# Modulation products moved from the RWKV preparation into the slots of the RWKV scan

## The chip, the cores and the metric

The kernel runs on one core of one Trainium2 chip. The time is that of one execution on the device, in microseconds (us); the kernel before has 4573.69 us as the median of three runs. Engine names: PE is TensorE, PEld its weight loads, DVE VectorE, ACT ScalarE, POOL GpSimd, SP SyncE, which here issues transfers only.

## The reference

Two layers of a trunk (an RWKV-7 mixer beside a gated DeltaNet, then an mLSTM; each followed by a gated ConvFFN) run for 128 context and 1024 latent tokens of width 1024. What matters here is the adaLN modulation, from which each layer takes shift, scale and gate before and after its mixer and its FFN:

```python
def adaln(cond, w, b):
    m = jax.nn.silu(cond) @ w + b
    return jnp.split(m[:, None, :], N_MOD, axis=-1)
...
sh1, sc1, g1, sh2, sc2, g2 = adaln(cond, P['ada_w'][layer], P['ada_b'][layer])
h = rms_norm(x, P['norm1_g'][layer]) * (1.0 + sc1) + sh1
...
x = x + g1 * y
```

`ada_w` is 2 x 1024 x 6144 in fp32, 48 MB. There are two vectors `cond` (context and latent), so the products are a matrix of 1024 x 12288 times two columns: little arithmetic and much weight. Only the first 2048 columns (shift and scale of the first norm) are needed before the first projection; all others are first used after the even layer's mixer.

## The kernel before

The program is a row of phases with a barrier of all engines between them. The ones that matter:

- **Setup and adaLN phase** (`setup_phase`, `adaln_phase`): the first 2048 columns, 8 units of 256. A unit is `product` (L296: for each of 8 slices of 128 rows, `cond` 128x2 is the stationary operand and 256 weight columns stream past it, into two rows of a bank), `copy` by ACT (L302), `turn` by PE (L309: the two rows of 256 become columns). Beside them ACT squares x (L390), DVE adds the squares (L398), PE sums over partitions (L405, L408), ACT makes the norm factor (L415, L417).
- **RWKV preparation** (`rwkv_prep_phase`): four iterations, one per pair of heads. ACT, DVE and PE pass data of 128x1152 to and fro: `lora` (L1197, L1201), gates, the norm (L1211), the decays (ACT `decays`, L1251 to L1255: `em`, `e_in`, `e_ex`, `e_inv`), the rows (DVE, L1332 to L1337), `rk`, then PE's `bonus` product (L1222) and DVE's `bonus_c` and `bonus_l` (L1351, L1352). Between them PE does `ada_step`s: ten units of 256 modulation columns per iteration, 40 in all, weights by transfers of 1 MB on SP's queue (L1168); ACT copies their rows (`ada_copies`), DVE takes the columns (L1356) at the end of an iteration.
- **RWKV scan** (`rwkv_scan_phase`): 18 slots, each the next chunk of 64 tokens in both directions for 8 heads, and a last one that drains. A slot computes the new chunk's `products` (L1755), `first` (L1729), the transposes `bk_tokens` (L1739) and `v_tokens` (L1764), then five levels of a blockwise inverse: `block_w` (L1462), `block_x` (transposes, L1478), `block_dy` (L1496), with ACT copying the transposed blocks (L1555) and DVE the rest. Two parts of other work per level stand `beside` them: for the old chunk `update`, `out_carried`, `out_own` (L1815, L1826, L1838), for the new one `rhs_carried`, `rhs_own` (L1782, L1793). Orders are written out by hand per engine; semaphores count steps. All 8 accumulator banks are in use: `ps` has 2 x 3, `pq` 2; `ps[:, g, 2]` are the two banks that take transposes and `first`.

SP loads a slot's rows (`un`, L1687, 512 KB twice, and `vv`) once the old chunk's `out_carried` is done in the slot before, then stores `yt` (L1705).

## Time and profile before

| what | us |
|---|---|
| median of 3 runs | 4573.69 (4571.16 to 4576.46) |
| span of the profiled execution, which lies among them | 4575.0 |
| adaLN phase | 52.5 to 96.25 |
| RWKV preparation | 516 to 801.3 |
| RWKV scan | 890 to 1486 |

The profile is of one execution. Times in its rows are from the span's start; an idle time in square brackets is that before the first instruction of a row, with what ended it. "issue" is a wait for nothing that the profile shows. The phases above are cut where the first instruction of a phase, or of the next, starts.

### The profile page before, as it was taken

Reading aid. Unit: us, or ns where it says so; the run is one execution under the profiler, and the core shown is the slowest. Engines: PE = TensorE matmul, PEld = TensorE weight load, DVE = VectorE, ACT = ScalarE, POOL = GpSimd, SP = SyncE. Lnnn points to the kernel's source line nnn. Section 1 sums busy time; section 2 is a strip of 40 time slices with the busy share of each in tenths; the row PEclk is TensorE's granted clock in tenths of the full one; section 3 lists DMA queues with packets and bytes.
Section 4 is the critical chain, followed back from the end, with each engine's and each line's share of the span. In section 5 each row is a group of like instructions: output and inputs, shape, how many; then the busy total and the mean of one; then the engine's idle time right before and its main releaser. Section 6 shows DMA issues by size and latency. Waiting matters only on the chain. (4 is left out here: it accounts for less than half of the span.)

```text
span 4575.0 us, 85777 instructions
## 1 busy us (share of the span) xinstructions
PE 3925.4 (86%) x34537; PEld 3566.9 (78%) x34537; DVE 2177.4 (48%) x3748; ACT 1019.5 (22%) x1709; POOL 881.1 (19%) x708
## 2 busy tenths in 40 slices
PE   5999888377777788589999999899397789999998
PEld 3999533266666677389999999799275789999998
DVE  2433455443333454647464556400366556556555
ACT  3100243422222343412010001201144122001001
POOL 2222000000000431111222222122023202222221
PEclk8999899698898799799999999999698899999999
DMA  3222476412121221411111111222032111111111
GB/s 137 83 93 88 150 262 239 155 44 58 44 58 36 84 90 42 159 32 40 43 36 47 41 42 32 64 88 79 29 98 84 57 33 37 50 39 37 46 44 64
DMA packets 418842, 341.24 MB, mean 75 GB/s; under 512 B 62340, under 2 KB 398397, under 8 KB 416029
## 3 DMA queue, kind: packets, MB, share of 16 engines
q1 hardware_dynamic: 407137, 268.20, 19.4%
q0 software_dynamic: 10304, 60.98, 3.3%
q10 hardware_dynamic: 1152, 8.39, 0.5%
q8 instruction: 200, 3.28, 0.3%
q14 instruction: 49, 0.40, 0.0%
HBM read 261.01 MB, written 76.48 MB: 74 GB/s over the span
## 5 line engine op out<-in xcount | busy, mean ns | idle before, releaser
L91 POOL TENSOR_TENSOR ffn_w_lower<-ffn_w,ffn_w_upper 128x1024 fp32r<-128x1024 f32 x164 | 393.1, 2397 | 1361.2 <-DVE ffn_w_upper L86 1361.2
L931 DVE SCALAR_TENSOR_TENSOR rstd<-u_tile,ffn_taps,rstd 128x945 f32<-128x945 f32 (+3 forms) x440 | 490.3, 1114 | 85.5 <-ACT rstd L878 71.5
L99 PE MATMUL ffn_ps<-HU,ffn_w_upper 128*128 128x384 f32 x2112 | 482.0, 336 | 28.9 <-DVE ffn_w_lower L91 25.9
L99 PE MATMUL ffn_ps<-HL,ffn_w_upper 128*128 128x384 f32 x2112 | 481.1, 335 | 0.0
L99 PE MATMUL ffn_ps<-HU,ffn_w_lower 128*128 128x384 f32 x2112 | 480.7, 335 | 0.0
L99 PEld LDWEIGHTS ffn_ps<-HU,ffn_w_upper 128*128 128x128 f32 x2112 | 377.4, 189 | 31.6 <-issue 29.0
L99 PEld LDWEIGHTS ffn_ps<-HL,ffn_w_upper 128*128 128x128 f32 x2112 | 378.0, 189 | 0.0
L99 PEld LDWEIGHTS ffn_ps<-HU,ffn_w_lower 128*128 128x128 f32 x2112 | 377.8, 188 | 0.0
L99 PE MATMUL ffn_out_ps<-g_upper,ffn_w_upper 128*128 128x384 f32 x1056 | 355.7, 337 | 22.9 <-DVE g_lower L91 14.4
L99 PE MATMUL ffn_out_ps<-g_lower,ffn_w_upper 128*128 128x384 f32 x1056 | 354.6, 336 | 0.0
L99 PE MATMUL ffn_out_ps<-g_upper,ffn_w_lower 128*128 128x384 f32 x1056 | 354.5, 336 | 0.0
L99 PE MATMUL in_ps<-HU,in_w_upper 128*128 128x384 f32 x1320 | 301.5, 336 | 29.2 <-DVE in_w_lower L91 26.8
L965 DVE SCALAR_TENSOR_TENSOR XT<-ffn_out_ps,tile_gate,XT 128x384 f32 (+3 forms) x320 | 157.9, 516 | 329.5 <-PE ffn_out_ps L99 328.2
L99 PE MATMUL in_ps<-HL,in_w_upper 128*128 128x384 f32 x1320 | 301.0, 335 | 0.0
L99 PE MATMUL in_ps<-HU,in_w_lower 128*128 128x384 f32 x1320 | 300.5, 335 | 0.0
L99 PEld LDWEIGHTS in_ps<-HU,in_w_upper 128*128 128x128 f32 x1320 | 235.8, 189 | 30.8 <-issue 28.1
L86 DVE CAST in_w_upper<-in_w 128x1024 fp32r<-128x1024 f32 x55 | 38.1, 693 | 450.6 <-PE in_ps L99 450.6
L99 PEld LDWEIGHTS in_ps<-HL,in_w_upper 128*128 128x128 f32 x1320 | 236.4, 189 | 0.0
L99 PEld LDWEIGHTS in_ps<-HU,in_w_lower 128*128 128x128 f32 x1320 | 236.1, 188 | 0.0
L874 ACT ACTIVATE u_tile<-ffn_ps 128x1152 f32<-128x1152 f32 x44 | 50.1, 1138 | 833.3 <-PE ffn_ps L99 833.3
L91 POOL TENSOR_TENSOR in_w_lower<-in_w,in_w_upper 128x1024 fp32r<-128x1024 f32 x51 | 122.0, 2391 | 534.8 <-DVE in_w_upper L86 534.8
L99 PEld LDWEIGHTS ffn_out_ps<-g_upper,ffn_w_upper 128*128 128x128 f32 x1056 | 199.7, 189 | 25.5 <-issue 15.1
(460 smaller groups left out, 6352.3 us busy)
## 6 DMA issues: line engine op xcount, KB each, us to landing
ffn_w<-in_ffn_w_in_dram SPq DMA_DIRECT2D x88, 512.0 KB
ada_w<-in_ada_w_dram SPq DMA_DIRECT2D x40, 1024.0 KB, 5.3
rwkv_units<-unit_rows POOLq DMA_DIRECT2D x8, 2304.0 KB, 9.3
un<-rwkv_units SPq DMA_DIRECT2D x36, 512.0 KB, 3.5
z_even<-z_tile POOLq DMA_DIRECT2D x31, 576.0 KB, 3.1
in_w<-in_ab_w_in_dram SPq DMA_DIRECT2D x31, 512.0 KB
gun<-gdn_units SPq DMA_DIRECT2D x72, 192.0 KB, 3.6
z_odd<-z_tile POOLq DMA_DIRECT2D x24, 576.0 KB, 4.8
```

The source lines that it names most:

```text
L86: return eng.tensor_copy(out.bitcast(F32R), x)
L91: return eng.tensor_tensor(out.bitcast(F32R), x, up, ALU.subtract)
L99: mm = pe.matmul(o, w(a).bitcast(F32R), r.bitcast(F32R), start=(first and n == 0), stop=(last and n == 2))
L874: act.activation(thirds(u[:]), whole(ps[:, 0]), ACT.Copy).then_inc(s["u_ok"], 1)
L931: dve.scalar_tensor_tensor(out=o, in0=i, scalar=tp[:, t:t + 1], in1=o, op0=ALU.mult, op1=ALU.add).then_inc(s["conv"] if n < NCONV else s[" ...
L965: dve.scalar_tensor_tensor(out=o, in0=po[:, n % 2, x - x0:y - x0], scalar=gt[:, h, cond:cond + 1], in1=o, op0=ALU.mult, op1=ALU.add).then_ ...
```

## The change

The 40 units of 256 columns leave the preparation, with their transfers, copies and the final sums (`adaln_finish`). They come back as 20 units of 512 columns in the scan, one in each of the 18 slots and two in the drain. The accumulator bank is won by using `ps[:, 0, 2]` alone for transposes (`turned_ps`): `first` goes to `pq`, `bk_tokens` is done in two halves with a copy between, and the blocks of both groups are copied by one instruction of 128x512 in place of two of 128x256. `ps[:, 1, 2]` is the unit's bank (`mod_ps`). `cond` is widened with zeros to 32 columns, and the 8 slices go to four column quarters of PE's array, two slices each; `turn` sums the quarters with a constant of ones (`quarters`). The units of the adaLN phase get the same form. The weights (2 MB per slot) lie in `HT`, which the scan leaves idle.

```diff
         for c in range(KD):
-            mm = pe.matmul(self.prod[self.part(k), 0:ADA_U], self.K["cond"][:, c, :], w(c), start=(c == 0), stop=(c == KD - 1))
+            q = c % 4 * 32
+            mm = pe.matmul(self.ps[q:q + 32, k, 0:ADA_U], self.K["cond"][:, c, :], w(c), start=(c < 4), stop=(c >= KD - 4))
         mm.then_inc(self.made[k], 1)
...
-        act.activation(self.rows[0:2, k, :], self.prod[self.part(k), 0:ADA_U], ACT.Copy).then_inc(self.out[k], 1)
+        act.activation(self.rows[:, k, :], self.ps[:, k, 0:ADA_U], ACT.Copy).then_inc(self.out[k], 1)
...
-            c = 2 * (i * (ADA_U // P) + m)
-            mm = pe.matmul(self.cols[:, c:c + 2], self.rows[0:2, k, m * P:m * P + P], self.K["ident"][0:2, 0:2],
-                           start=True, stop=True)
+            c = ADA_U + 2 * (i // 2 * (ADA_U // P) + m)
+            mm = pe.matmul(self.ps[:, k, c:c + 2], self.rows[:, k, m * P:m * P + P], self.K["quarters"][:], start=True, stop=True)
...
-                    def ada_step(it, i):
-
-                        if i < ADA_N:
-                            n = half * it + i // 2
-                            pe.wait_ge(s[f"ada_in{i % 2}"], 16 * n + 16)
-                            ada.product(pe, i % 2, lambda c: aw[:, i % 2, c, :], n)
-                        if i:
-                            if i == 1:
-                                pe.wait_ge(s["ada_cols"], it)
-                            ada.turn(pe, (i - 1) % 2, half * it + (i - 1) // 2, i - 1)
...
                             lora(0)
-                            ada_step(it, 0)
                             ac.wait(pe, "sg_l0", it)
                             for b, (x, y) in banks():
                                 mm = pe.matmul(ps[:, 0, b, 0:y - x], K["ones64"][:], gx[:, x:y], start=True, stop=True)
                             pe_.did(mm, "norm")
-                            ada_step(it, 1)
-                            ada_step(it, 2)
                             ac.wait(pe, "log_l", it)
                             lora(1)
-                            for i in range(3, ADA_N + 1):
-                                ada_step(it, i)
...
-    ac.wait(pe, f"{q}X{level - 1}")
+    ac.wait(pe, f"{B['taken'](q)}X{level - 1}")
...
+        turned_ps, mod_ps = ps[:, 0, 2], ps[:, 1, 2]
+        idle = K["HT"][:].rearrange("p k t -> p (k t)")
+        mw = idle[:, 0:2 * KD * MOD_U].rearrange("p (b k c) -> p b k c", b=2, k=KD)
+        mrows = idle[:, 2 * KD * MOD_U:(2 * KD + 1) * MOD_U]
+        mod = K["mod"][:].rearrange("p l g k n -> p (l g k n)")
+        m_src = A["ada_w"].rearrange("l (k p) (n c) -> l n p k c", p=P, c=MOD_U)
+        B = {"Y": Y, "W": W, "Xc": Xc, "x": lambda g: turned_ps[:, g * 256:g * 256 + 256], "taken": lambda q: q // 2 * 2, "diag": lambda q, r, h, d: NA[HALF[r], q, h, r, d, 0, :]}
...
+                    def mod_load(it, k, layer):
+
+                        src = m_src[layer, 2 * it + (k + (MOD_HEAD if layer == 0 else MOD_HEAD - MOD_LAYER))]
+                        early(sp, src)
+                        if not isinstance(it, int) or it:
+                            n = 2 * it + (k - 1)
+                            sp.lower_val(n) if not isinstance(n, int) else None
+                            sp.wait_ge(s["mod_made"], n)
+                        sp.dma_start(mw[:, k], src).then_inc(s[f"mod_in{k}"], 16)
...
+                    def turns(it, layer):
+                        for k in range(2):
+                            turn((it, 2 * k), (it + 1, 2 * k))
+                            mod_load(it + 1, k, layer)
...
+                    split = (MOD_LAYER - MOD_HEAD) // 2
+                    with sp.Fori(1, split - 1) as it:
+                        turns(it, 0)
+                    with sp.Fori(split - 1, NCH - 1) as it:
+                        turns(it, 1)
+                    for k in range(2):
+                        mod_load(NCH, k, 1)
+                        turn((NCH - 1, 2 * k), None)
...
-                            ac.wait(pe, f"{b[1] + 1}X5", b[0])
+                            pac.wait(pe, f"{b[1]}R", b[0])
...
-                            mm = pe.matmul(ps[HALF[r], h, 2, o:o + 64], u[:, 0, :], u[:, 2 + r, :], start=True, stop=True)
+                            mm = pe.matmul(pq[HALF[r], h, o:o + 64], u[:, 0, :], u[:, 2 + r, :], start=True, stop=True)
...
-                    def bk_tokens(step):
+                    def bk_tokens(step, g):
                         it, a = step
-                        dv.wait(pe, f"{a}Z1", it)
+                        b = previous(step)
+                        if g:
+                            ac.wait(pe, f"{a}bk0", it)
+                        elif b is not None:
+                            ac.wait(pe, f"{b[1]}X5", b[0])
                         settle(pe, B)
...
+                    def mod_product(step, half):
+                        it, a = step
+                        if half == 0:
+                            pe.wait_ge(s[f"mod_in{a // 2}"], it * 16 + 16)
+                            pe.wait_ge(s["mod_out"], 2 * it + a // 2)
+                            settle(pe, B)
+                        for c in range(4 * half, 4 * half + 4):
+                            x = slice(c % 4 * 32, c % 4 * 32 + 32)
+                            mm = pe.matmul(mod_ps[x, :], K["cond"][:, c, :], mw[:, a // 2, c, :], start=half == 0, stop=half == 1)
+                        if half:
+                            mm.then_inc(s["mod_made"], 1)
+
+                    def mod_turn(step):
+                        it, a = step
+                        pe.wait_ge(s["mod_rows"], 2 * it + (a // 2 + 1))
+                        settle(pe, B)
+                        for m in range(MOD_U // P):
+                            mm = pe.matmul(mod_ps[:, 2 * m:2 * m + 2], mrows[:, m * P:m * P + P], K["quarters"][:], start=True, stop=True)
+                        mm.then_inc(s["mod_turned"], 1)
...
-                            for stage in (update, out_carried, out_own):
+                            for stage, n in ((update, 0), (out_carried, 1), (out_own, None)):
                                 for g in range(2):
                                     stage(old, g)
+                                if n is not None:
+                                    mod_product((NCH, 2 * n), 0)
+                                    mod_product((NCH, 2 * n), 1)
+                                    mod_turn((NCH, 2 * n))
                             return
                         products(new, 0)
+                        bk_tokens(new, 0)
                         first(new)
                         products(new, 1)
-                        bk_tokens(new)
+                        bk_tokens(new, 1)
                         if old is not None:
+                            dv.wait(pe, f"{a}Z1", it)
                             solve(old)
                         v_tokens(new)
...
                             each(block_x, l)
+                            if l in (2, 3):
+                                mod_product(new, l - 2)
+                            if l == 5:
+                                mod_turn(new)
                             beside(l, 0)
                             each(block_dy, l)
                             beside(l, 1)
...
-                                for g in range(2):
-                                    block_act(act, ps, inverse_steps(it), K, B, a + g, g, l)
+                                pe_.wait(act, f"{a + 1}x{l - 1}", it)
+                                ac.did(act.activation(Xc[:].rearrange("p g l t -> p (g l t)"), turned_ps, ACT.Copy), f"{a}X{l - 1}")
+
+                        def mod_rows(step):
+                            n = 2 * step[0] + step[1] // 2
+                            act.wait_ge(s["mod_made"], n + 1)
+                            act.wait_ge(s["mod_turned"], n)
+                            act.activation(mrows, mod_ps, ACT.Copy).then_inc(s["mod_rows"], 1)
...
                                    f"{a}v{r}")
                         levels(1, 2, 3)
                         if old is not None:
                             out()
+                        mod_rows(new)
                         levels(4, 5)
...
+                    def mod_take(step):
+                        n = 2 * step[0] + step[1] // 2
+                        dve.wait_ge(s["mod_turned"], n + 1)
+                        dve.tensor_copy(mod[:, bass.ds(n * 8 + 8 * MOD_HEAD, 8)], mod_ps[:, 0:8]).then_inc(s["mod_out"], 1)
...
                                         block_dve(dve, ps, st, K, B, a + g, g, l)
+                                    if l == 5:
+                                        mod_take(new)
...
+                        if new is None:
+                            for k in range(2):
+                                mod_take((NCH, 2 * k))
                     slots(nc, dve, slot)
+                    dve.wait_ge(s["mod_out"], 2 * NCH + 2)
+                    adaln_finish(chain(dve, s["dve_chain"]), dve, K, (ADA_HEAD // P, 96), [(0, 1), (1, 0), (1, 1)])
```

PE's order in an iteration of the preparation; `ada_prod` and `ada_cols` are the units' banks, `prep_ps` the phase's own. Before:

```order
L1201 MATMUL prep_ps<-ad,w_a_up 128x512 x2
L1186 ISA
L296 MATMUL ada_prod<-ada_w,cond 2x256 x8
L1077 ISA
L1211 MATMUL prep_ps<-HT,ones_66 128x128
L1211 MATMUL prep_ps<-HT,ones_66 128x512 x2
L296 MATMUL ada_prod<-ada_w,cond 2x256 x8
L306 REGISTER_ALU
L309 MATMUL ada_cols<-ident,ada_rows 128x2 x2
```

And of the change, the whole of an iteration after its first `lora`:

```order
L1170 MATMUL prep_ps<-ad,w_a_up 128x512 x2
L1084 ISA
L1179 MATMUL prep_ps<-HT,ones_67 128x128
L1179 MATMUL prep_ps<-HT,ones_67 128x512 x2
L1084 REGISTER_ALU
L1166 MATMUL prep_ps<-rstd,w_a_up 128x128
L1166 MATMUL prep_ps<-rstd,w_a_up 128x512 x2
L1170 MATMUL prep_ps<-ad,w_a_up 128x128
L1170 MATMUL prep_ps<-ad,w_a_up 128x512 x2
L1084 REGISTER_ALU x2
L1186 MATMUL prep_ps<-HT,ones_67 128x128
L1186 MATMUL prep_ps<-HT,ones_67 128x512 x2
```

Only the phase's own products are left on PE: the norm (L1211 before, L1179 now) and the bonus (L1222, L1186) follow their inputs with no unit ahead of them.

PE's order at the start of a slot in the scan's loop, from `products` to `v_tokens`. Before:

```order
L1755 MATMUL scan_ps<-un 128x128 x8
L1077 REGISTER_ALU
L1729 MATMUL scan_ps<-un 64x64 x16
L1755 MATMUL scan_ps<-un 128x128 x8
L1077 ISA
L1739 MATMUL scan_ps<-ident,un 128x128 x8
L1077 REGISTER_ALU
L1805 MATMUL post_ps<-Rb,X 64x64 x16
L1077 ISA
L1764 MATMUL scan_ps<-ident,vv 128x128 x4
```

And of the change:

```order
L1752 MATMUL scan_ps<-un 128x128 x8
L1084 REGISTER_ALU
L1716 MATMUL scan_ps<-ident,un 128x128 x4
L1084 REGISTER_ALU
L1703 MATMUL post_ps<-un 64x64 x16
L1752 MATMUL scan_ps<-un 128x128 x8
L1084 ISA
L1716 MATMUL scan_ps<-ident,un 128x128 x4
L1084 ISA
L1802 MATMUL post_ps<-Rb,X 64x64 x16
L1084 REGISTER_ALU
L1761 MATMUL scan_ps<-ident,vv 128x128 x4
```

Half of the transposes (L1739, now L1716) moved ahead of `first`, which now writes `post_ps`; the number of products is the same.

PE's order in the second level of a slot, from the transposes on. Before:

```order
L1478 MATMUL scan_ps<-ident,Y 128x128 x4
L1077 REGISTER_ALU
L1826 MATMUL post_ps<-un,S_scaled 64x64 x8
L1077 REGISTER_ALU x2
L1496 MATMUL scan_ps<-W,Xc 64x64 x8
```

And of the change (`HT` holds the unit's weights here):

```order
L1427 MATMUL scan_ps<-ident,Y 128x128 x4
L1723 ISA
L1724 REGISTER_ALU
L1728 MATMUL scan_ps<-HT,cond 32x512 x4
L1823 MATMUL post_ps<-un,S_scaled 64x64 x8
L1084 REGISTER_ALU x2
L1445 MATMUL scan_ps<-W,Xc 64x64 x8
```

Four products of 512 columns stand between the transposes and the work beside them; the third level has four more, the fifth the four of `mod_turn`.

## Rows read from the trace of the kernel before

**Rows 1.** Stretches adaLN, preparation, scan: length, busy PE, PEld, DVE, ACT, POOL; clock, DMA, GB/s.
```profile
52.50:96.25 43.75, 38.61 (x172) 16.94 (x172) 9.38 (x13) 16.39 (x20) 0.00 (x0) 0.89 0.00 0
516.00:801.30 285.30, 239.30 (x944) 100.10 (x944) 147.36 (x146) 104.24 (x141) 6.58 (x12) 0.88 0.73 253
890.00:1486.00 596.00, 438.43 (x11520) 378.12 (x11520) 223.24 (x525) 157.34 (x360) 43.06 (x74) 0.89 0.19 50
```

**Rows 2.** Timeline, adaLN phase: start, duration, engine, line, count, idle before.
```profile
61.90 2.21 ACT L390 ACTIVATE squares<-XT 128x1152 f32<-128x1152 f32 x2
...
66.11 3.62 PE L296 MATMUL ada_prod<-ada_head_w,cond 128*2 128x256 f32 x16
...
84.46 2.10 PE L408 MATMUL square_sums<-squares,ones 128*128 128x384 f32 x6
...
90.03 1.14 PE L309 MATMUL ada_cols<-ident,ada_rows 2*128 2x2 f32 x8
90.14 0.38 ACT L302 ACTIVATE ada_rows<-ada_prod 2x256 f32<-2x256 f32 x1 [7.77 <-PE ada_prod L296]
...
94.36 1.16 ACT L417 ACTIVATE rstd<-rstd 128x1152 f32<-128x1152 f32 x1
```

**Rows 3.** Waits of DVE in the preparation: us in total, times, longest.
```profile
DVE HT L1351 <- PE prep_ps L1222: 44.9, 4, 11.8
DVE HT L1297 <- ACT HT L1244: 41.6, 8, 8.8
DVE unit_rows L1332 <- ACT unit_rows L1254: 32.2, 4, 8.8
...
DVE HT L1341 <- ACT HT L1263: 5.0, 4, 2.0
```

**Rows 4.** Timeline, end of the preparation: ACT's `decays`, DVE's `adaln_finish`.
```profile
774.20 0.23 ACT L1251 ACTIVATE EM<-half_end 128x18 f32 x1
...
775.37 1.15 ACT L1254 ACTIVATE unit_rows<-HT 128x1152 f32<-128x1152 f32 x1
...
795.67 0.52 DVE L323 TENSOR_TENSOR mod<-mod,PT 128x80 f32<-128x80 f32 x2
...
798.48 0.17 DVE L329 TENSOR_TENSOR gain<-gain,PT 128x8 f32<-128x8 f32 x1
```

**Rows 5.** Stretches with a lora, a bonus, and the drain's `out_carried`; columns as in rows 1.
```profile
526.40:530.40 4.00, 3.94 (x6) 1.92 (x7) 0.78 (x1) 2.44 (x2) 0.00 (x0) 0.50 1.03 400
592.80:595.00 2.20, 2.20 (x7) 0.92 (x7) 0.00 (x0) 0.00 (x0) 0.00 (x0) 1.00 1.08 353
...
1477.00:1479.00 2.00, 1.97 (x32) 1.80 (x32) 0.00 (x0) 0.00 (x0) 1.01 (x1) 0.50 0.00 0
```

**Rows 6.** Timeline of PE in a slot of the scan.
```profile
1190.23 0.69 PE L1462 MATMUL scan_ps<-Y,NA 64*64 64x64 f32 x32
1192.26 0.66 PE L1478 MATMUL scan_ps<-ident,Y 128*128 128x128 f32 x4 [1.33 <-ACT uv_tok L1925]
1192.84 0.69 PE L1815 MATMUL post_ps<-uv_tok,bk_tok 128*64 128x64 f32 x16
...
1204.21 0.71 PE L1462 MATMUL scan_ps<-Y,NA 64*64 64x64 f32 x25 [2.43 <-issue]
```

**Rows 7.** Timeline of ACT in the same slot.
```profile
1195.88 0.66 ACT L1555 ACTIVATE Xc<-scan_ps 128x256 f32<-128x256 f32 x2 [2.49 <-PE scan_ps L1478]
...
1201.64 0.60 ACT L1902 ACTIVATE yt<-post_ps 128x512 f32<-128x512 f32 x1 [1.59 <-PE post_ps L1838]
```

**Rows 8.** Waits of PE in the scan: largest and smallest of nine on issue.
```profile
PE scan_ps L1496 <- issue: 21.7, 13, 2.6
...
PE post_ps L1782 <- issue: 3.1, 3, 1.3
```

**Rows 9.** Transfers from 500 to 1490 us: the instruction queue, and issues to landing.
```profile
q8 instruction: 108, 1.77, 0.7%
...
ada_w<-in_ada_w_dram SPq DMA_DIRECT2D x40, 1024.0 KB, 5.3
```

More of the change, by code:

```diff
@@ L173, in _ @@
                     pool.nop().then_inc(s["consts"], 1)
+                    for q in range(4):
+                        x = slice(q * 32, q * 32 + 32)
+                        link(pool.tensor_copy(K["quarters"][x, :], K["ident"][x, q * 32:q * 32 + 2]))
                     link(pool.memset(K["ones"][:], 1.0))
@@ L372, in _ @@
                         dve.wait_ge(ada.turned[k], units // 2)
-                    link(dve.tensor_copy(flat[:, 0:2 * ADA_HEAD // P], cols[:, 0:2 * ADA_HEAD // P]))
+                    link(ada.take(dve, flat[:, 0:2 * ADA_HEAD // P], units))
                     adaln_finish(link, dve, K, (0, ADA_HEAD // P), [(0, 0)])
@@ L1232, in _ @@
                             it = 2 * j + k
-                            def ada_copies(a, b):
-                                for i in range(a, b):
-                                    ada.copy(act, i % 2, half * it + i // 2)
                             def gates(d):
@@ L1352, in _ @@
                             dv.did(dve.tensor_tensor(ks[:, CTX:T], v[:, CTX:T], lat(ps[:, 0]), ALU.mult), "bonus_l")
-                            for p in range(2):
-                                dve.wait_ge(ada.turned[p], half * it + half)
-                            n_cols = 2 * ADA_N * ADA_U // P
-                            dve.tensor_copy(flat[:, bass.ds(n_cols * it + 2 * ADA_HEAD // P, n_cols)],
-                                            cols[:, 0:n_cols]).then_inc(s["ada_cols"], 1)
-                    dve.wait_ge(s["ada_cols"], ADA_ITS)
-                    adaln_finish(chain(dve, s["dve_chain"]), dve, K, (ADA_HEAD // P, 96), [(0, 1), (1, 0), (1, 1)])
                 @block.gpsimd
@@ L1644, in rwkv_scan_phase @@
                 prs = (a, a + 1)
-                pre_pe += [f"{a}a", f"{a}y0", f"{a + 1}a", f"{a}bk", f"{a}v"]
-                pre_act += [f"{a}bk0", f"{a}bk1", f"{a}v0", f"{a}v1"]
-                for lst, kind in ((pre_pe, "pe"), (pre_dve, "dve"), (pre_act, "act")):
+                pre_pe += [f"{a}a", f"{a}bk0", f"{a}y0", f"{a + 1}a", f"{a}bk1", f"{a}v"]
+                pre_act += [f"{a}bk0", f"{a}bk1", f"{a}v0", f"{a}v1"] + [f"{a}X{l}" for l in range(NL - 1)]
+                for lst, kind in ((pre_pe, "pe"), (pre_dve, "dve")):
                     lst += block_order(kind, prs, False)
@@ L1913, in slot @@
                             solved()
+                            for k in range(2):
+                                mod_rows((NCH, 2 * k))
                             out()
@@ L1933, in slot @@
                                                scale=-1.0), f"{a}R")
-                        for g in range(2):
-                            q = a + g
-                            pe_.wait(act, f"{q}x{NL - 2}", it)
-                            ac.did(act.activation(X[:, q].rearrange("p l t -> p (l t)"), ps[:, g, 2, 0:256], ACT.Copy),
-                                   f"{q}X{NL - 2}")
+                        pe_.wait(act, f"{a + 1}x{NL - 2}", it)
+                        ac.did(act.activation(X[:, a:a + 2].rearrange("p q l t -> p (q l t)"), turned_ps, ACT.Copy), f"{a}X{NL - 2}")
                     slots(nc, act, slot)
```

113 lines of the change are left out of this document (41 added, 72 removed).

## The prediction

> **What bounds the kernel now.** I read the busy time by stage first [rows 1]. In the adaLN phase and in the preparation PE is busy for 38.6 of 43.75 us and 239 of 285.3, while no other engine comes past 52%: both wait for the modulation's products. In the scan PE is busy for 438 of 596 us at a mean granted clock of 0.89, DVE for 223, ACT for 157: PE is also what a slot of the scan has least of. So the change takes work from PE in two stages and gives it back to PE in a third, and what decides is how much cheaper it comes back. Then I read DVE's waits in the preparation [rows 3], which say what its iterations lose, and the timeline of one slot of the scan [rows 6, 7], which gives the price of a product there.
>
> **AdaLN phase: about 16 us less.** A unit's 16 passes of 256 columns take 3.62 us at full clock, one after another, 0.226 a pass [rows 2]. In four column quarters they could run four at a time, 0.9 us, or 1.8 at the lower of the two clock levels (1.2 in place of 2.4 GHz). Then ACT sets the pace. From the start at 52.5: first product 1.8; four times a copy (0.38) and two squares (2.21), 10.4; the last add 1.4; two sums over partitions of six passes each, the second 2.10, so 4.2 (8 at half clock); a last product and copy 1.3 to 2.2. From the end of the last copy (90.52) to the end of the norm factor (95.52) the rows have 5.0, which stays. The sum is 76.5 to 81.3 in place of 95.5: 14 to 19 less, and I take 16.
>
> **Preparation: about 51 us less.** The path of an iteration runs through DVE, so I go through DVE's waits [rows 3].
> - For `e_ex` (L1332): 32.2 us in four. ACT starts `decays` late, since the copy of a product stands ahead of it. Without units `decays` starts when DVE is done, and from `em` to the end of `e_ex` it takes 774.20 to 776.52, 2.3 us [rows 4]. With 0.1 for the hand-over four are 9.6: 22.6 less.
> - For the bonus (L1351): 44.9 us; PE has five units in front of it. Alone, its six passes take 2.2 us at full clock [rows 5]. But PE will have stood still through the whole second half of DVE's work, and in the lora that follows such a pause, with the same columns, six passes fill 4.0 us at 0.50 of the clock. Four times 4.3 are 17.2: 27.7 less (35 less if the clock stays up).
> - For `rinv` (L1341): 5.0 us, gone, since the norm no longer waits behind a unit.
> - For the gates (L1297): 41.6 us in eight. PE is now at the lower clock for every first lora; the longest wait, 8.8, is of that kind. I add 4.
>
> 22.6 + 27.7 + 5.0 - 4 = 51. Bounds: 45 (every product on the path at half clock) to 60. `adaln_finish`, 795.67 to 798.65 on DVE, moves to the end of the scan [rows 4]. It costs nothing at either place: here the store of the bonus keeps the phase open until 801.3 [rows 1], there `out_own`, `yt` and its store do; without that cover it would be 3.0.
>
> **Slots of the scan: about 2.8 us more, 18 times.** A product of a unit is now 16 passes of 512 columns, 0.45 us each after the row above, 7.2 in line. What do column tiles give? With 64 columns a pass would be 0.057 in line; 16 on two halves (L1815) take 0.69 from the first start to the last end, and 32 on four 64x64 quarters (L1462) the same [rows 6]. Less the length of the last pass (about 0.2), these are 1.8 and 3.7 at a time. I take four at a time for the four quarters: 1.8, and 0.1 for the changes of form. The row nearest to `mod_turn` is L309, eight passes in 1.14 [rows 2]. The copy of both groups' blocks takes 0.60 (as L1902) in place of 0.66 for two, but starts only when both are there [rows 7]. That shows where no product stands behind the transposes (levels 1 and 4): 0.25. Together 1.9 + 1.14 + 0.25 = 3.3.
>
> All of it stands on PE in levels where PE has hardly a gap but those marked "issue": nine groups from 21.7 to 3.1, 100 us in sum, 5.6 a slot [rows 8]. Such a wait comes when PE has worked off its queue and nothing new is there; the one before 1204.21 took 2.43 [rows 6]. Long passes in the queue carry PE over a part of it. How much the trace doesn't show: from nothing to some 2 us a slot. I take 0.5, since the waits lie at a few places and the units at three others. So 2.8 a slot, 50 in all. Bounds: 1.2 (22 in all) with 2 us covered; 4.9 (88) with two passes at a time and nothing covered.
>
> At no price: ACT's copy `mod_rows` (0.6; ACT stands idle for three quarters of the scan), DVE's `mod_take` (behind the fifth level's W, ahead of Y, which waits for a later product anyway), the halves of `bk_tokens` (the same eight transposes: ACT's row of copies starts 0.6 earlier, but half of the transposes pushes `first` and all behind it back by as much, so the 1.33 before the first level's transposes stays [rows 6]). The 2 MB per slot: 1 MB landed in 5.3 us [rows 9], so I reckon with 10. They are issued behind `yt`'s store, needed most of a slot later, and landed before the next chunk's rows queue behind them on SP.
>
> **Drain: 10 us more.** Two units in series, with PE at 0.50 of its clock there (32 passes in 1.97 us) [rows 5]. Each is a product of 1.9 to 3.6, a copy of 0.6, a turn of 1.14, hand-overs of 0.3: 4 to 5.6. Two, less 0.9 for a wait for DVE that they cover, are 7 to 10.5; I take 10.
>
> **Sum.** -16 - 51 + 50 + 10 = -7, on the profiled execution's 4575.0: 4568. The median of the runs shown is 1.3 lower, so I say 4567, a hair on the good side of no change.
>
> **A rule against it.** Row 1192.84 starts 0.08 before the transposes ahead of it have ended, so the row shows a change of form that costs about 0.1 [rows 6]. The Trainium skill, "TensorEngine Tiling (Array Packing)", section Key Properties, says that a change of tiling mode drains TensorE. By it each of a slot's four new changes would cost up to the length of a last pass, 0.2; that is 14 in all against the 4 in my sum, and the total would be 4577. The same page's table of speedups gives up to 4 for 32 columns, as I take it.
>
> **Rivals.**
> - *The issue waits swallow the units* (0.22). For it: 5.6 us a slot of such waits. Against: they lie where the units don't. At 1.2 a slot: -16 - 51 + 22 + 10 = -35, 4539.
> - *The quarters run two at a time* (0.15). For it: with all 128 rows in use the trace shows only two at a time [rows 6]. Against: four of 64x64 do run together. 1.8 more a slot: 4567 + 32 = 4599, slower.
> - *The issue waits grow* (0.16). PE's instructions come in over a transfer queue of their own, 108 packets in 1.77 MB [rows 9], 16 KB each. The scan's code grows by some 3%, and for a third of every slot 2 MB now pass the same 16 DMA engines. If every slot gets half of one more such wait of 2.43, that is 22: 4589, slower; it decides from 0.9 us a slot. The Trainium skill, "Runtime: NRT & Kernel Launch", section Instruction fetch mechanics, says that code is fetched in blocks of 16 KiB while the block before runs, mostly hidden. The trace agrees on the size and not on the hiding.
> - *The preparation doesn't get shorter by that much* (0.06): ACT and DVE keep half of the waits among themselves. 25 less gained: 4592.
>
> **How the numbers follow.** My forecast (0.41) has its own range from 4555 to 4577, with 2.3 to 3.4 a slot; about half of it lies below the bound of 0.2% (9 us), which is what a measurement of this kernel can tell from no change. Faster: 0.22 + 0.20 = 0.42. Same: 0.21 and a little of the rivals that end just above, 0.24. Slower: 0.34. The range of 4535 to 4605 takes in the rivals and leaves out the ends, where two of them meet or the products run in line (+97).
>
> **What will show it.** AdaLN phase of 25 to 29 us; iterations of the preparation about 13 us shorter, with waits for L1351 near 4.3 and for `e_ex` near 2.4; in the scan 16 passes of a unit in 1.8 us, and slots longer by 2.3 to 3.4. It would be wrong if the passes of a unit start one after another, if PE waits for the unit's weights, or if the sum of issue waits in the scan leaves 80 to 120.

## The result, and the profile after

| | us |
|---|---|
| predicted | 4567 (4535 to 4605), "a hair on the good side of no change" |
| before, median of 18 runs on the same chip | 4575.60 (4564.24 to 4583.72) |
| after, median of 18 runs | 4585.14 (4574.61 to 4595.68) |
| ratio | 1.0022, 95% interval 1.0013 to 1.0032 |
| span of the profiled execution | 4582.4, before 4575.0 |

The change makes the kernel 0.2% slower; I had forecast 0.15% faster. The stretches of the kernel after, columns as in [rows 1]: adaLN phase, preparation, RWKV scan (to the first instruction of the GDN scan), GDN scan (to the first of the phase behind).

```profile
52.25:84.10 31.85, 26.78 (x172) 14.73 (x172) 9.38 (x13) 16.55 (x20) 0.00 (x0) 0.61 0.00 1
504.95:738.20 233.25, 89.17 (x144) 35.98 (x144) 143.68 (x128) 90.13 (x101) 6.40 (x12) 0.54 0.32 129
828.10:1485.90 657.80, 512.09 (x12000) 417.97 (x12000) 228.65 (x559) 160.12 (x272) 43.18 (x74) 0.87 0.35 110
1485.90:1844.50 358.60, 284.62 (x4948) 252.91 (x4948) 172.30 (x539) 126.22 (x379) 120.36 (x142) 0.90 0.23 70
```

Two stretches of the kernel before with the same ends, since those of [rows 1] are rounded a little:

```profile
890.50:1485.90 595.40, 438.43 (x11520) 378.12 (x11520) 223.11 (x525) 157.34 (x360) 43.06 (x74) 0.89 0.19 50
1485.90:1832.70 346.80, 283.02 (x4948) 252.90 (x4948) 171.82 (x539) 126.63 (x379) 120.13 (x142) 0.91 0.24 73
```

So the adaLN phase is 11.9 shorter (16 forecast), the preparation 52.0 (51), the scan with its drain 62.4 longer (60), and the GDN scan, of whose code the change rewrites nothing that runs, 11.8 longer. With what lies between these stages (1.5 more) and behind them (4.4 less) that is the 7.4 between the two profiled executions, where I had forecast -7. On these rows I was nearly right and one unexpected term, the GDN scan, tipped it. The experiments show that the scan's agreement is luck, and leave the GDN scan's 11.8 open.

DVE's waits in the preparation after, which answer to [rows 3]: the bonus, the gates, `e_ex`.

```profile
DVE HT L1253 <- ACT HT L1204: 41.1, 8, 8.8
DVE HT L1307 <- PE prep_ps L1186: 16.9, 4, 4.4
...
DVE unit_rows L1288 <- ACT unit_rows L1214: 15.1, 4, 3.8
```

The timeline of PE in one slot after, which answers to [rows 6], and SP's row for the transfer that runs beside its second half:

```profile
1111.81 0.66 PE L1716 MATMUL scan_ps<-ident,un 128*128 128x128 f32 x4
...
1119.44 0.66 PE L1427 MATMUL scan_ps<-ident,Y 128*128 128x128 f32 x4
1120.03 1.07 PE L1728 MATMUL scan_ps<-HT,cond 128*32 128x512 f32 x8
...
1134.89 0.27 PE L1411 MATMUL scan_ps<-Y,NA 64*64 64x64 f32 x1 [1.85 <-issue]
...
1141.66 1.16 PE L1752 MATMUL scan_ps<-un 64*128 64x128 f32 x16 [1.29 <-issue]
1144.60 1.08 PE L1716 MATMUL scan_ps<-ident,un 128*128 128x128 f32 x4 [1.78 <-issue]
```

```profile
1129.43 0.40 SPq L1670 DMA_DIRECT2D HT<-in_ada_w_dram  x1
```

Half of a product, 8 passes of 512 columns, takes 1.07 (3.6 if they ran in line), so four passes run at a time. The transposes (L1716) take 0.66 in this slot and 1.08 in the next, behind two waits marked "issue". Such waits, the transfer that passes beside them, and the clock are what the experiments are about. All of PE's waits on "issue" in the scan after, 93.3 in sum where the kernel before has 100.1 [rows 8] (the sums named below are made in the same way):

```profile
PE scan_ps L1411 <- issue: 29.4, 15, 3.8
PE scan_ps L1445 <- issue: 24.0, 19, 3.4
...
PE post_ps L1790 <- issue: 12.2, 7, 3.5
PE scan_ps L1716 <- issue: 10.3, 7, 2.0
PE scan_ps L1752 <- issue: 8.8, 5, 5.6
...
PE post_ps L1823 <- issue: 6.9, 11, 1.2
...
PE scan_ps L1427 <- issue: 1.7, 1, 1.7
```

### The profile page after: what moved, and what is told of

It is laid out like the page before. It is cut to its first block and busy times, and to the rows that moved or that the text cites. A ratio compares the mean times of both kernels' runs of the same rounds, so it can differ in the third digit from the quotient of the medians.

```text
span 4582.4 us, 84803 instructions
## 1 busy us (share of the span) xinstructions
PE 3837.3 (84%) x34217; PEld 3540.8 (77%) x34217; DVE 2179.6 (48%) x3765; ACT 1007.9 (22%) x1581; POOL 881.9 (19%) x712
## 5 line engine op out<-in xcount | busy, mean ns | idle before, releaser
L99 PEld LDWEIGHTS ffn_out_ps<-g_upper,ffn_w_upper 128*128 128x128 f32 x1056 | 199.5, 189 | 25.5 <-issue 15.1
```

The costliest lines, as they stand in the source:

```text
L99: mm = pe.matmul(o, w(a).bitcast(F32R), r.bitcast(F32R), start=(first and n == 0), stop=(last and n == 2))
```

## The experiments

"Place" below is the start of the RWKV scan's loop in PE's program, in instructions of 64 bytes behind a multiple of 16 KB (256 instructions), counted in the built program. That code comes in by such blocks shows in the waits: of the 65 issue waits in the scan after, 60 end at the first products behind a multiple of 256 (instructions 3 to 7), and 4 at the first behind the jump back to the loop's start. The kernel before has 145, the changed one 222. In the kernel before, and in those built on it, the waits lie 6 instructions further behind the counted multiples, in `form_banks` and `form_banks_at72` 8, so that their places are better read as that much lower. Dummy matmuls move the place, four instructions each:

```diff
                 def _(pe):
+                    for _ in range(8):
+                        pe.matmul(ps[:, 0, 0, 0:2], K["ident"][:], K["ident"][:, 0:2], start=True, stop=True)
```

Each profile row below is the RWKV scan of its kernel, cut like the rows above and with the same columns, unless said otherwise. A time is the median of the run's executions; the ratio behind it is to the kernel before, run beside it on the same chip, with its 95% interval.

**The GDN scan: four runs, and a theory left open.** My first theory was that unchanged code got slower by sitting at another place. `a_pad8` and `b_pad18` are the diff above in the GDN scan, 8 in the changed kernel, 18 in the one before; `b_pad10` has 10 in the one before:

> The changed kernel with 8 small matmuls (128x2, results overwritten) at the head of PE's program in the GDN scan, whose code is otherwise untouched. They are 32 instructions of PE of 64 bytes each, so all code behind them sits 2 KB further on. The loop of the GDN scan has 2355 instructions of PE (147 KB, counted in the built program). If code comes in by blocks of 16 KB, as the packets of the instruction queue in the trace, the loop lay across 10 blocks before the change, lies across 11 in the changed kernel, and across 10 again here. Theory 'position of the code': the GDN scan goes from 316 back to 303 to 307 us, and the time falls by 9 to 12, to about 4574. Rival 'something that the RWKV scan leaves behind' (buffers at other places, transfers, the clock): the scan stays at 316 and the time at 4585 to 4587, the eight matmuls costing about 1.

> The kernel before with 18 such matmuls at the head of PE's program in the GDN scan: 72 instructions, so that its loop starts at the same place of a 16 KB block as in the changed kernel and lies across 11 blocks in place of 10. No part of the change is made. Theory 'position of the code': the GDN scan goes from 304.6 to 313 to 318 us plus 1 to 2 for the matmuls, and since all code behind is at the place that it has in the changed kernel too (one instruction off), the phases behind the RWKV scan together take about the 3097 of the changed kernel in place of 3090. Time 4581 to 4586. Rival 'something that the RWKV scan leaves behind': 304.6 plus 1 to 2, time 4576 to 4578.

> The kernel before with 10 small matmuls (40 instructions) at the head of PE's program in the GDN scan, whose loop then starts 212 instructions behind a 16 KB bound and ends in the eleventh block. Theory 'position of the code': GDN scan with what lies between it and the next phase 353 to 360 us in place of 346.8, and its issue waits near 20 in place of 12. Rival 'the position is no matter, these are differences from run to run': 346 to 350.

> The changed kernel once more, unaltered. Theory 'position of the code makes the GDN scan longer': GDN scan with what follows to the next phase 354 to 360 us once more, time 8 to 14 above the kernel before. Rival 'from run to run': 346 to 352, time 0 to 8 above. The RWKV scan's own spread is read from it too: 650 to 660.

`a_pad8`: 4572.7, ratio 1.0004 (0.9992 to 1.0016), GDN scan 351.1. `b_pad18`: 4572.5, 1.0007 (0.9994 to 1.0021), 355.3. `b_pad10`: 1.0000 (0.9986 to 1.0014), 350.6. `a_again`, the changed kernel itself: 4582.1, 1.0030 (1.0018 to 1.0041), so the slowdown stands; but its profile has

```profile
826.50:1476.00 649.50, 517.23 (x12000) 423.53 (x12000) 228.58 (x558) 160.12 (x272) 43.26 (x74) 0.86 0.35 111
1476.00:1826.10 350.10, 275.30 (x4948) 245.27 (x4948) 171.61 (x539) 125.73 (x378) 120.29 (x142) 0.94 0.24 72
```

350.1 in the GDN scan with unaltered code, where the first profile had 358.6. This profile is of the fastest of 11 executions, 4568.7. Stretches of one execution differ by some 8 us from run to run, in both scans, and the GDN scan's 11.8 can hardly be told from that. The times don't settle the theory: the 8 dummies bring the changed kernel from 1.0022 and 1.0030 down to 1.0004, as it forecast, while the 18 in the kernel before, which by the same theory should have cost it some 10 us, cost nothing clear.

**One part alone: the quarters.** `form_all` gives the kernel before the new units, in the adaLN phase and in the preparation:

```diff
+            q = c % 4 * 32
+            mm = pe.matmul(self.ps[q:q + 32, k, 0:ADA_U], self.K["cond"][:, c, :], w(c), start=(c < 4), stop=(c >= KD - 4))
...
+                        if i == 0:
+                            pe.wait_ge(s["ada_cols"], it)
```

> One part of the change alone: the product of a unit in four column quarters, its turn with the quarters and the shared bank, in the adaLN phase and in the preparation; the units stay in the preparation, 256 columns each, and the RWKV scan is that of before, at the same place of the code. My theory (the form is what saves in the adaLN phase; in the preparation a unit's 3.6 on PE becomes 1 to 2): adaLN phase 11 to 12 shorter as in the changed kernel; the preparation, whose ACT still copies ahead of the decays and whose bonus still stands behind five units, 20 to 40 shorter, RWKV scan and all behind unchanged. Time 4525 to 4545, below both kernels. Rival (what counts in the preparation is that units are gone from ACT's and PE's order, not what they cost): the preparation gets less than 10 shorter, time 4555 to 4565.

4539.9, ratio 0.9935 (0.9919 to 0.9951): faster than both kernels. Its row for the preparation:

```profile
503.70:768.20 264.50, 201.97 (x944) 97.66 (x944) 146.61 (x146) 104.09 (x141) 6.57 (x12) 0.54 0.78 272
```

so its 40 units cost 31 us over the preparation without units. The scan of the changed kernel, which takes them over, is 54 to 62 longer than before. At these places of the code the gain comes from the form, not from the move.

**The transfers.** `a_load_once` leaves out all but the first two transfers:

```diff
                             turn((it, 2 * k), (it + 1, 2 * k))
-                            mod_load(it + 1, k, layer)
...
-                        mod_load(NCH, k, 1)
...
-                            pe.wait_ge(s[f"mod_in{a // 2}"], it * 16 + 16)
+                            pe.wait_ge(s[f"mod_in{a // 2}"], 16)
```

> The changed kernel with the weights of only the first two units loaded, and all later products made from these (so the later modulation is not the reference's): 18 transfers of 2 MB, beside the slots, are left out. Nothing else of the scan changes; eight small matmuls at the head of the GDN scan as in the run before. Theory 'the transfers are hidden': RWKV scan 648 to 658, as in the changed kernel. Rival 'the 2 MB hold up the code's own queue and the chunk's rows' (my rival 3): 10 to 40 us shorter, 615 to 645, with the sum of issue waits on PE down by as much.

Its scan:

```profile
825.60:1439.00 613.40, 498.28 (x12000) 403.60 (x12000) 227.98 (x558) 160.12 (x272) 42.86 (x72) 0.90 0.20 56
```

4529.4, ratio 0.9906 (0.9890 to 0.9923), 43 under `a_pad8`, which has the same 8 dummies ahead of its GDN scan. The same products, with the loop's start at the same place, take 36 to 44 us less without the transfers. PE's issue waits fall from 93.3 (first profile after) or 79.8 (second) to 63.1, and the granted clock rises from 0.87 or 0.86 to 0.90. My rival of growing issue waits had one half of this: the issue waits make 17 to 30 us of the difference, and PE's busy time, 498.28 in place of 512.09 or 517.23, the rest. `a_banks` takes the units out altogether, and `a_loads_only` puts the transfers back alone:

```diff
-                            mod_load(it + 1, k, layer)
...
-                            if l in (2, 3):
-                                mod_product(new, l - 2)
-                            if l == 5:
-                                mod_turn(new)
...
-                        mod_rows(new)
...
-                                        mod_take(new)
```

> The changed kernel without any modulation in the RWKV scan (no transfers, products, copies, turns, so the later modulation is set to zero and not the reference's); what is left of the change there is the order of the banks: one bank for all transposes, the two halves of the BK transposes, one copy of both groups' blocks, y0 in the other pair of banks. Theory 'the units are the price, the order of the banks costs 0.25 a slot': RWKV scan 592 to 604. Rival 'one bank for all transposes makes PE and ACT wait for each other': 610 to 630, so that the units themselves cost only half of what the slots lose.

> The kernel with the change's order of banks alone (584 us in the RWKV scan), and with the transfers of the units' weights put back, 2 MB beside each slot behind the store of yt, but nothing that uses them (no products, turns, copies; the later modulation is set to zero and not the reference's). Theory 'the transfers hold up the code of PE': what leaving them out gave back, 38 to 44 us, comes as a loss here, since PE waits for code with or without products: RWKV scan 610 to 632, issue waits 20 to 40 above the 85 of the kernel without transfers. Rival 'transfers only cost together with the products' (PE late by the products, buffers free later): scan below 600.

`a_banks`: 4503.2, ratio 0.9852 (0.9836 to 0.9869); `a_loads_only`: 4540.1, 0.9937 (0.9922 to 0.9952), 37 us more. The scan of `a_banks`:

```profile
826.70:1410.70 584.00, 441.74 (x11520) 375.76 (x11520) 227.60 (x540) 150.13 (x252) 43.24 (x74) 0.90 0.19 51
```

Two of PE's waits in it (total, times, longest):

```profile
PE scan_ps L1411 <- issue: 24.4, 15, 3.0
...
PE scan_ps L1445 <- issue: 17.3, 14, 2.1
```

The scan of `a_loads_only`:

```profile
823.90:1455.00 631.10, 466.12 (x11520) 397.29 (x11520) 228.48 (x539) 150.24 (x252) 43.05 (x74) 0.84 0.36 114
```

The same two waits in `a_loads_only`:

```profile
PE scan_ps L1411 <- issue: 38.1, 19, 3.3
PE scan_ps L1445 <- issue: 27.9, 22, 2.2
```

Nothing reads these weights, PE's code is the same and at the same place, and the scan is 47 us longer. The same 11520 passes keep PE busy for 24 us more, at a lower clock, and PE's issue waits, longer at the same lines, are 109.0 in place of 84.7.

`a_spread` cuts each transfer in four that start a level apart:

```diff
+                        for j in range(4):
+                            if j and beside is not None:
+                                sp.wait_ge(s["pe"], marks[j - 1])
+                            sp.dma_start(mw[:, k, 2 * j:2 * j + 2], part[j]).then_inc(s[f"mod_in{k}"], 16)
```

> The changed kernel with each unit's 2 MB in four transfers of 512 KB, the first behind the store of yt as before, the other three when PE has done the transposes of level 1, 2 and 3 of the slot that runs beside (output is the reference's; eight small matmuls at the head of the GDN scan as before). Theory 'a packet of code stands behind all that is queued on its DMA engine': with at most 512 KB queued a wait behind it is a quarter as long, RWKV scan 615 to 640, time 4535 to 4560. Rival 'code and weights share the engines' bandwidth, however it is cut': each packet of code meets as much traffic as before, scan 648 to 660, time 4570 to 4580.

The rival's forecast holds: 4573.4, ratio 1.0009 (0.9997 to 1.0020), where `a_pad8`, with the same 8 dummies ahead of its GDN scan, has 1.0004; scan 651.4 against 649.5 to 657.8. Spread out, the bytes cost the same. That code and weights share bandwidth is not shown by this: in the scan after, a packet of code takes 1.07 us (median of 35) while other transfers keep more than half of the DMA engines busy, and 1.02 otherwise.

**The products.** `a_half` and, with the loop's start at the place of the changed kernel, `half_at222`:

```diff
-                        for c in range(4 * half, 4 * half + 4):
+                        else:
+                            return
+                        for c in range(4):
```

> The changed kernel with half of each unit's product in the RWKV scan: the four matmuls of the second half (8 of 16 passes of 512 columns, and the place in the third level where they stand) are left out, so the later modulation is not the reference's; copy, turn, transfers and banks stay. Eight small matmuls at the head of the GDN scan keep that scan's loop across 10 blocks. Theory 'the passes themselves are what a slot pays': the row of 8 passes takes 1.06 us, and behind it PE's next loads of weights have a gap of 0.84, so 18 slots and 2 units at the end give back at least 20 x 1.06 = 21 us, and with the gap 38: RWKV scan 615 to 637 in place of 652 to 658. Rival 'a product is partly covered by waits for code': less than 12 back, scan above 640.

> The changed kernel with half of each unit's product left out (later modulation not the reference's), and 12 small matmuls at the head of PE's program in the RWKV scan, so that its loop starts where it does in the changed kernel, at 222. The run with half products at place 174 had given 671 us. Theory 'that run lost by its place what it gained by its work': here 615 to 640, that is 10 to 38 below the 650 to 658 of the changed kernel. Rival 'with the transfers beside it PE waits for code whatever it has to do': 645 to 672.

`a_half`: 4581.0, ratio 1.0017 (1.0007 to 1.0026), scan 670.6. `half_at222`: 4586.9, 1.0027 (1.0016 to 1.0039). The scan of `half_at222`:

```profile
823.80:1489.10 665.30, 525.37 (x11864) 441.23 (x11865) 231.34 (x558) 160.02 (x272) 42.86 (x72) 0.82 0.34 108
```

With half of the products gone nothing is gained, and the mean granted clock is 0.82. That would fit a slot whose length PE's own work doesn't set where the transfers pass. It isn't shown: without these products the loop has 2800 instructions in place of 2832, so the code behind them lies at other places, and what a place can do follows.

**The place of the code.** `form_banks` joins the parts that had paid: quarters in the preparation, and the scan of `a_banks`.

> A version with the parts that paid: column quarters in the adaLN phase and in the preparation, where all units stay, and the new order of the banks in the RWKV scan without units. The whole modulation is computed. From the stages measured: preparation 264, RWKV scan 584, the rest as before; time 31 (quarters) + 11 (banks) under the kernel before: 4522 to 4536 where that takes 4572. Rival 'the 11 us of the banks were the place of the code or a difference from run to run': 4538 to 4545, as with the quarters alone.

Its scan:

```profile
858.40:1483.00 624.60, 457.75 (x11520) 386.55 (x11520) 223.64 (x525) 150.24 (x252) 43.12 (x74) 0.89 0.18 48
```

A miss: 4562.9, ratio 0.9982 (0.9973 to 0.9991), above `form_all`. The scan's code is that of `a_banks`, without transfers, and takes 624.6 in place of 584.0 (this profile is of the slowest of 11 executions, 4577.0). Its place is 152; that of `a_banks` is 72. Dummy matmuls exchange them (to within the 8 instructions named above):

> The kernel with the change's order of banks and no modulation in the RWKV scan (later modulation zero, not the reference's), with 20 small matmuls (80 instructions) at the head of PE's program in the scan: its loop then starts 152 instructions behind a bound of 16 KB, as in the version that keeps the units in the preparation, where the same scan took 625 us, in place of 72, where it took 584. Theory 'the place of the code decides': 612 to 632, issue waits near 110 in place of 85. Rival 'the difference comes from what runs ahead of the scan, or from run to run': 582 to 594.

> The other way round: the version with column quarters in both phases, units in the preparation and the new order of banks, with 44 small matmuls at the head of PE's program in the RWKV scan, so that its loop starts at 72. Theory 'the place of the code decides': RWKV scan 580 to 592 (and 2 to 4 for the matmuls), time 4520 to 4534, where the kernel before takes 4572. Rival 'what runs ahead of the scan': scan 615 to 632, time 4558 to 4570.

The scan of `banks_at152`:

```profile
825.40:1446.90 621.50, 466.12 (x11560) 396.80 (x11560) 229.24 (x540) 150.15 (x252) 43.24 (x74) 0.88 0.18 48
```

And of `form_banks_at72`:

```profile
854.20:1453.20 599.00, 464.80 (x11608) 395.94 (x11608) 224.98 (x525) 150.03 (x252) 43.15 (x74) 0.90 0.18 50
```

At 152 the banks alone rise from 584.0 to 621.5 (4545.2, ratio 0.9927, 0.9899 to 0.9955), their issue waits from 84.7 to 105.0. At 72 `form_banks` falls from 624.6 to 599.0, 44 dummies included (4548.4, 0.9945, 0.9927 to 0.9963), less than I expected. The place is worth 26 to 37 us in these profiles, and 17 and 34 us by the ratios of the times, which don't hang on one execution. Then the changed kernel itself, unaltered but for its place:

> The changed kernel with 26 small matmuls at the head of PE's program in the RWKV scan: its loop starts at 70 in place of 222; its output is the reference's. Theory 'the place of the code decides': the scan leaves its 650 to 658 by more than 10 us; if 70 is as good a place as for the banks alone, 615 to 640, and the time falls below that of the kernel before, to 4535 to 4560. Rival 'place is no matter here': 650 to 662 and 4576 to 4586.

> The changed kernel with 45 small matmuls at the head of PE's program in the RWKV scan (some 3 to 5 us at half clock): the loop starts at 146, a third place; the output is the reference's. Theory 'every place is a draw of its own': RWKV scan anywhere from 630 to 665 and not the mean of the other two; time 4545 to 4590. Rival 'the place that the changed kernel has is an unlucky one': 632 to 645, as at 70, time 4548 to 4562. What the two share: a loop of 2832 instructions touches 12 blocks at all three places, so the count of blocks can't be what decides.

> The changed kernel with only the first two units' weights loaded (later modulation not the reference's), its scan's loop at 70 as in the run before. Theory 'the transfers cost some 40 us by themselves wherever the code lies': 35 to 50 less than the run before in the RWKV scan. Rival 'what looked like the price of the transfers is mostly the place': less than 20 below the run before.

The scan of `after_at70`:

```profile
824.90:1460.90 636.00, 513.87 (x12052) 420.67 (x12052) 228.80 (x559) 160.13 (x272) 43.19 (x74) 0.88 0.36 113
```

Of `after_at146`:

```profile
827.00:1503.20 676.20, 534.30 (x12090) 436.47 (x12090) 230.89 (x558) 160.13 (x272) 43.20 (x74) 0.85 0.34 107
```

And of `load_once_at70`:

```profile
827.00:1449.70 622.70, 511.25 (x12052) 416.82 (x12053) 228.51 (x558) 160.21 (x272) 43.00 (x73) 0.89 0.20 55
```

`after_at70`: 4552.3, ratio 0.9949 (0.9929 to 0.9968). `after_at146`: 4586.3, 1.0025 (1.0012 to 1.0038), its scan above both forecasts. With 222 at 1.0022 and 1.0030, two places of three make the same change slower, and one makes it 0.5% faster. `load_once_at70` (4533.8, 0.9909, 0.9887 to 0.9932) met the rival, less than 20: without the transfers the scan is 13 us shorter there and the kernel 18 (with 8 more dummies ahead of its GDN scan), where it was 36 to 44 in the scan at 222 and 47 beside the banks alone. So what the transfers cost hangs on the place too.

One control turned out differently from the theory. `b_scan11` moves the scan of the kernel before from 145 to 9:

> The kernel before with 30 such matmuls at the head of PE's program in the RWKV scan, 120 instructions: its loop of 2732 instructions then lies across 11 blocks of 16 KB in place of 12, and the GDN scan's still across 10. Theory 'position of the code': each of the scan's 7 turns of the loop saves one wait for code of 2.4 to 3.7 us, 17 to 26 together, less 2 for the matmuls: RWKV scan 571 to 582 in place of 595, time 4552 to 4563. Rival 'something that the RWKV scan leaves behind' says nothing of this kernel; if waits for code don't go by the blocks that a loop touches, the scan is 2 longer at most and the time 4576 to 4579.

Its scan:

```profile
886.30:1478.80 592.50, 449.00 (x11580) 389.36 (x11580) 223.57 (x525) 156.45 (x360) 43.14 (x74) 0.90 0.18 51
```

4561.5, ratio 0.9985 (0.9971 to 0.9998), scan 592.5 against 595.4. The instruction queue during the scan of `b_scan11` (packets, MB, share of the engines):

```profile
q8 instruction: 98, 1.61, 1.1%
```

The same row of the kernel before:

```profile
q8 instruction: 103, 1.69, 1.2%
```

Five packets fewer, and the scan is 2.9 shorter, dummies included, where the theory had 13 to 24; the whole kernel is 0.15% faster. The number of blocks is not what decides, neither here nor between 70, 146 and 222, where the loop lies across 12 blocks each time.

## Why the prediction was wrong, step by step

- **AdaLN phase, -16: mis-sized, measured -11.9.** The phase's mean granted clock is 0.61, near the lower level; before it was 0.89 [rows 1]. By the timeline a product takes 1.93 and a turn 1.01 until the sums, 2.81 from one product to the next without a pause, so PE sets the pace and not ACT's 2.6. My 14 to 19 let ACT set the pace throughout.

```profile
56.80 1.93 PE L299 MATMUL ada_ps<-ada_head_w,cond 128*32 128x256 f32 x16
58.66 1.01 PE L312 MATMUL ada_ps<-quarters,ada_rows 128*128 128x2 f32 x4
59.61 1.93 PE L299 MATMUL ada_ps<-ada_head_w,cond 128*32 128x256 f32 x16
```

- **Preparation, -51: right, measured -52.** The bonus came to 16.9 (17.2 forecast), `rinv` to nothing. `e_ex` fell to 15.1, not 9.6, and the gates didn't grow: 41.1. The two errors cancel.
- **The passes of a unit: right.** Four at a time, 1.07 for half a product. A change of form that drains PE, the rule I weighed, doesn't show: the product of 1120.03 starts 0.07 before the transposes ahead of it end (such ends are modelled). My figure of 4 for these changes is not that of my sum, where they stand with 18 x 0.1 = 1.8, so the rule would have given about 4580.
- **Slots and drain, +60: the sum near (+54 and +62 in two profiles), its terms not.** This is the step that failed: "at no price" for the 2 MB per slot, and 0.5 for what the issue waits cover. The transfers cost 13 to 47 us. Without them, with loops that start at 70 and 72, all 20 units cost 622.7 - 584.0 = 39 with 26 dummies, under 2 us each, where I had 56 (2.54 in each of 18 slots and 10 in the drain); beside the transfers, 636.0 - 631.1 = 5. The loops with units are some 100 instructions longer, so their code lies at other places from the first unit on, and a place alone is worth as much: 39 and 5 are not prices by themselves. But the issue waits move as the rivals have it. They fall where units come in, from 84.7 to 66.7 without transfers and from 109.0 to 76.3 beside them, and they grow with the transfers, from 84.7 to 109.0 and from 66.7 to 76.3. So the waits swallow a part of the units and grow as well. I had taken the two as alternatives, and my test for them, a sum of issue waits outside 80 to 120, could not see them together: it is 93.3, and 79.8 in the second profile. That the sum came near is luck.
- **The GDN scan: no term.** Of the 14 us between forecast and measurement on the profiled executions 11.8 stand there, 4.1 in the adaLN phase and 2.4 in the scan, less 4 elsewhere. Why the GDN scan took longer stays open.
- **The place of the code: no term at all.** Between 70, 146 and 222 the scan takes 636.0, 676.2 and 649.5 to 657.8. The swing of 40 us is six times my forecast of -7, so the sign of this change could not be read from work and waits. At 70 the measured time is 0.5% under the kernel before.

The Trainium skill, "Runtime: NRT & Kernel Launch", section Instruction fetch mechanics, has code fetched in 16 KiB blocks behind the running one, mostly hidden. The trace agrees on the size; hidden it is not, with 63 to 110 us of issue waits in a scan.

What is shown: moving the code of the changed kernel or of the banks alone, or taking away the transfers, moves the scan's time, PE's issue waits and mostly its mean granted clock together. That these waits are waits for code no row names, but the traces show it: of the 65 issue waits in the scan after, 62, with 92.2 of the 93.3 us, end 1.1 to 2.1 us after a packet of 16 KB of the instruction queue has ended, where 16% of moments taken at random do; in each of the 20 profiles 94% or more of the scan's issue waits end so, and 94% or more stand at a bound of a block or behind the jump to the loop's start. What stays open: how the transfers lengthen them, though the packets themselves take no longer, and how place acts. That a bound of a block falls into a stretch of short passes or into one that PE waits through anyhow would fit, but no run tells it. Open too: how far the kernel before would move at places other than 145 and 9, and so what the change is worth over all places.

## What to carry to other kernels

Where a PE-bound loop is much longer than 16 KB of code and shows waits on "issue", price a change by what it adds to the code and to the transfers beside it, not by its passes alone, and time it at two or three places of the code (a few dummy matmuls ahead of the loop) before believing a gain or a loss under 1%. Look for the part of a change that pays by itself: here the column quarters alone, with the units left where they were, give 0.65%, and moving the units away gives that back at two of three places and gains nothing over it at the third (0.5%). Two profiles of one kernel differ by 8 us in one stage here, so a stage's difference of that size is no finding.

## What the runs showed that I had not expected

- The same instructions of PE, moved by 80 instructions, took 37.5 us more (584.0 to 621.5, 6%): 20.3 more of issue waits and 24.4 more of busy time, dummies included, less 7.7 of other waits. Waits and longer passes come together.
- In the slot shown above the clock falls after PE has stood still. Two stretches of the slot shown above in the changed kernel, during the transfer (a DMA share of 0.99) and behind it:

```profile
1130.00:1136.00 6.00, 3.63 (x109) 3.04 (x107) 1.89 (x5) 0.81 (x2) 0.00 (x0) 1.00 0.99 335
1136.00:1149.00 13.00, 9.93 (x171) 8.97 (x172) 4.01 (x10) 2.17 (x4) 0.00 (x0) 0.65 0.07 23
```

The wait of 1.85 lies in the first, still at 1.00; the second, where PE works off more and waits 1.29 and 1.78 again, has 0.65.

- Taking away half of PE's longest passes, by which the code behind them moved as well, lowered the mean granted clock from 0.87 to 0.82 and left the time as it was.
